# x and the state space parameters laid out by columns ahead of a one-core decoder layer, and the opening's products stepped with x

## The chip, the cores and the metric

The kernel runs on one core of one Trainium2 chip, in one launch. The metric is the device time of that launch in microseconds (us), median of the runs. The core has a matrix engine (TensorE, PE in the rows, whose weight loads stand as PEld), VectorE (DVE), ScalarE (ACT), GpSimd (POOL) and SyncE (SP, which here only issues DMAs). They run their own instruction streams side by side and wait for each other on semaphores. SP and ACT each have a DMA queue, in the rows SPq and ACTq.

## The reference, cut to what matters

One layer over 1024 positions of width 1024: a gated token mixer (a state space branch beside dilated window attention), a LayerNorm, a mixture of 64 experts and a second LayerNorm. Only the opening of the state space branch is touched:

```python
proj = x @ w_in + b_in                        # u is its first 512 columns
lam = complex(lam_re, lam_im); dt = exp(log_dt)[:, None]
lam_bar = exp(lam * dt)                       # 32 groups x 64 states
b_bar = ((lam_bar - 1.0) / lam)[:, :, None] * complex(b_re, b_im)
bu = einsum('blgc,gpc->blgp', u, b_bar)
states = associative_scan(combine, (lam_bar, bu))
y = real(einsum('blgp,gcp->blgc', states, c)) + d_skip * u
```

Inputs are arrays of 32-bit floats. The kernel gets them as tensors in memory, and may lay them out there as it likes ahead of the launch (the weights of the experts already are).

## The kernel before, in words

All of it is in one function, `mixer_input`, which makes five instruction streams (`opening_sync`, `opening_tensor`, `opening_scalar`, `opening_vector`, `opening_pool`) written out by hand; the order in each is the order of the code. What follows the opening (attention, the mixer's end, routing, experts) is not touched.

The products with x need x with its columns on the partitions, as two parts, `xT_hi` and `xT_lo`, whose sum is x: a product is three matmuls (`mm3`, lines 88 to 92), hi by hi, hi by lo and lo by hi. x comes by rows (`x_tok`, eight DMAs of 512 KB, L425). `turn_x(n)` (L490) turns it on PE, four 128x128 blocks at a time into PSUM, in 16 turns; `high(n)` (L578, ACT) copies a turn out as the high part, and `low(n)` (L637, DVE) takes the difference. Eight turns (four of the eight position classes `s`) stand ahead of the products, the other eight and one of `c_rows` (L524) between them, by the table `LATER`.

The u products run in 16 steps n: eight slices k of the weight for the first four classes s, then the eight again for the other four. A step is 4 classes by 3 matmuls (L90 to L92). Its weight slice comes by L422 into one of four raw buffers, ACT makes the high part (`split_hi`, L386), DVE the low (`split_lo`, L626), into one of two buffers each; so `split_hi(n)` waits until step n - 2 has used them. PE waits for the low part of a step, and at k = 0 for all turns of the half. `evacuate(s)` (L631, DVE) adds the bias and frees a bank of PSUM.

Beside this the parameters are made. Four loads on ACT's queue (dt, 56 rows of bias, lam_re, lam_im) are turned on PE after turn 1 (L499, L501) and copied out by ACT (L586, L587: `lam_raw`, `bias_T`). POOL first writes its constants (`cst["write"]`, L131 to L149: the identity and the masks), then waits for `lam_raw` and runs one long chain of small operations (`s5_parameters`, L170 to L258). In order, it hands out a denominator (DVE answers with its reciprocal, L655), the factors (`fac_ready`), the powers (`pow_ready`), and the rest (`par_ready`). DVE uses the factors in six operations (`s5_inputs`, L395 to L397, `b_bar`) and factors of c and the powers in six large ones (`s5_outputs`, steps 0 to 5, L410 to L414, `c_pow`), one after each of the last six `split_lo`.

Behind the last evacuation DVE makes the first `w_stage` (`stage`, L674 to L680), POOL copies `u_stage` (L474), and PE turns both (L535, L537), which opens a loop of eight rounds (`TURNS`) over all engines; L550, L561, L604 to L614 belong to it. PE waits ahead of it for all evacuations, for `cpow_ready` (all six steps of `s5_outputs`) and for `staged`.

Of the kernel before, what the change touches and what calls it, by code (L numbers as in the profile page):

```python
# [302 lines left out]
def mixer_input(nc, m, cst, io, xT_hi, xT_lo, keep, scr, first):  # L303
# [5 lines left out]
    with ExitStack() as stack:  # L309
# [7 lines left out]
        bias_rows = a.sb("bias_rows", [NB_COL, P])  # L317
        u_tok = keep["u_tok"]
        lam_rows = a.sb("lam_rows", [PAIRS, 3, P])
        dt_rows = a.sb("dt_rows", [PAIRS, 2])  # L320
# [3 lines left out]
        c_rows = a.sb("c_rows", [P, 2, 2, P])  # L324
# [21 lines left out]
        ld_x = [m.sem(f"ld_x{j}") for j in range(NT)]  # L346
        ld_dt, dt_ready, ld_lam, lam_copied = (m.sem(n) for n in ("ld_dt", "dt_ready", "ld_lam", "lam_copied"))
        ld_w = [m.sem(f"ld_uw{j}") for j in range(RAW)]
        ld_par, ld_bias = m.sem("ld_par"), m.sem("ld_bias")
        x_turned, x_hi_made, x_lo_made = m.sem("x_turned"), m.sem("x_hi_made"), m.sem("x_lo_made")  # L350
        p_turned, p_copied = m.sem("p_turned"), m.sem("p_copied")
# [11 lines left out]
        x_d = io["x"][0].rearrange("(p s) d -> p s d", s=NT)  # L363
# [9 lines left out]
        ps_bias, ps_lam = ps_u[:, 2, 0, :], ps_u[:, 3, 0, :]  # L373

        N_PAR = 4

        LATER = {0: (8,), 1: (9,), 2: (10,), 3: (11,), 4: (12,), 5: (13, 14), 6: (15,)}
# [10 lines left out]
        def s5_inputs(dve, ch):  # L388

            dve.wait_ge(fac_ready, 1)  # L390
            dve.wait_ge(ld_par, 16 * (2 + 8 + 1))
# [7 lines left out]
        def s5_outputs(dve, ch, step):  # L399
# [6 lines left out]
            if step < 2:  # L406
                if (part, step) == (0, 0):
                    dve.wait_ge(p_copied, N_PAR)
                    dve.wait_ge(pow_ready, 1)
# [8 lines left out]
        def opening_sync(sp):  # L418
# [5 lines left out]
            for s in range(NT):  # L424
                sp.dma_start(x_tok[:, s, :], x_d[:, s, :]).then_inc(ld_x[s], 16)  # L425
                if 2 <= s < 2 + RAW:
                    load_w(s - 2)
            for n in range(RAW, 2 * RAW - 1):
                load_w(n)
            for j, n in enumerate(("ssm_b_re", "ssm_b_im")):  # L430
                sp.dma_start(b_raw[:, j, :, :], io[n][0].rearrange("(a g) n c -> (g n) a c", g=2)).then_inc(ld_par, 16)
            for j, n in enumerate(("ssm_c_re", "ssm_c_im")):
                for half in range(2):
                    for g in range(2):
                        sp.dma_start(c_rows[:, j, half, SSM_N * g:SSM_N * g + SSM_N],
                                     io[n][0, 16 * half + g:16 * half + 16:2].rearrange("a c n -> a c n")).then_inc(ld_par, 16)
# [23 lines left out]
        def opening_pool(pool):  # L460
            cst["write"](pool)
            pool.memset(zeros[:, :], 0.0).then_inc(zero_ready, 1)
            pool.wait_ge(lam_copied, 4)
# [4 lines left out]
            pool.sem_inc(par_ready, 1)  # L468
            for it in range(TURNS):
# [11 lines left out]
        def opening_tensor(pe):  # L481
            pe.wait_ge(cst["ident_ready"], 1)
            def turn_x(n):
                s, h = n // 2, n % 2
                pe.wait_ge(ld_x[s], 16)
                if n >= 4:
                    pe.wait_ge(x_hi_made, n - 3)
                    pe.wait_ge(x_lo_made, n - 3)
                for j in range(4):
                    ins = pe.transpose(ps_x[:, n % 4, P * j:P * j + P],  # L490
                                       x_tok[:, s, 4 * h + j:D:KD], ident[:, :])
                ins.then_inc(x_turned, 1)

            for n in range(NT):
                turn_x(n)
                if n == 1:
                    pe.wait_ge(ld_lam, 16 * 3)
                    pe.wait_ge(dt_ready, 1)
                    pe.transpose(ps_bias[:, 0:NB_COL], bias_rows[:, :], ident[0:NB_COL, 0:NB_COL])  # L499
                    for j in range(3):  # L500
                        ins = pe.transpose(ps_lam[:, 32 * j:32 * j + PAIRS], lam_rows[:, j, :], ident[0:PAIRS, 0:PAIRS])  # L501
                    ins.then_inc(p_turned, 1)
# [2408 lines left out]
```

## Time and profile before

| | us |
|---|---|
| median of 3 runs | 2104.72 |
| lowest and highest run | 2102.4, 2110.13 |
| the profiled execution | 2110.43 |
| its span, first to last instruction | 2108.7 |
| PE busy in the span | 1988.2 (94%) |
| DVE, ACT, POOL busy | 1125.3, 771.8, 536.2 |
| mean granted clock of PE | 0.976 of full |

A row of the timeline gives the start, the time that the instruction or the merged run of instructions took, engine, line, operation, tiles and shapes, and in brackets how long the engine had been idle and what ended that. Two operations of one engine overlap slightly in it, so the distance between starts tells the pace, and the duration the time of a single one. An "x4" is four instructions merged in one row.

### The profile page before, as it was taken

What the parts mean: (1) busy time and instruction counts of PE and PEld (TensorE: products, weight loads), DVE (VectorE), ACT (ScalarE), POOL (GpSimd) and SP (SyncE); (2) the same over time, 40 slices, a digit from 0 to 9 for tenths busy, and PEclk for the clock granted to TensorE, in tenths of its full rate; (3) what the DMA queues carried; (4) which work ended last, traced back from release to release, by engine and by line L of the source; (5) the groups of instructions that cost most, each with busy time, mean ns of one, the idle gap of its engine ahead of it and who ended that gap; (6) DMA issues with size and microseconds to landing.
All of it is one profiled execution on the core that took longest, in us unless ns stands there. A gap on an engine that the chain in (4) does not pass through costs nothing. (4 is left out here: it accounts for less than half of the span.)

```text
span 2108.7 us, 39053 instructions
## 1 busy us (share of the span) xinstructions
PE 1988.2 (94%) x12849; PEld 1722.0 (82%) x12849; DVE 1125.3 (53%) x3371; ACT 771.8 (37%) x1517; POOL 536.2 (25%) x969
## 2 busy tenths in 40 slices
PE   7799999999999889999899989999999999999992
PEld 7778888888988778888687778888888888999881
DVE  5734664556356542322556755555555556666654
ACT  4332553355244431111434023333333333333334
POOL 7155555100023300000100223334433332222120
PEclk9999999999999999999899999999999999999996
DMA  5522132211234421110342399999999999999995
GB/s 166 130 60 65 46 86 71 61 46 46 77 105 127 135 60 40 50 51 9 125 145 80 139 314 321 308 308 315 319 323 320 317 308 372 373 373 340 346 345 175
DMA packets 181200, 390.19 MB, mean 185 GB/s; under 512 B 26553, under 2 KB 121149, under 8 KB 155510
## 3 DMA queue, kind: packets, MB, share of 16 engines
q1 hardware_dynamic: 155568, 317.52, 41.8%
q0 software_dynamic: 25376, 71.46, 15.3%
q8 instruction: 52, 0.85, 0.2%
q14 instruction: 38, 0.31, 0.0%
q10 hardware_dynamic: 166, 0.05, 0.0%
HBM read 330.94 MB, written 64.98 MB: 188 GB/s over the span
## 5 line engine op out<-in xcount | busy, mean ns | idle before, releaser
L2616 PE MATMUL ps_gu<-xe,w_raw 128*128 128x144 f32 (+4 forms) x4224 | 524.8, 285 | 0.0
L2616 PEld LDWEIGHTS ps_gu<-xe,w_raw 128*128 128x128 f32 x4224 | 513.1, 191 | 0.2
L2663 ACT ACTIVATE w_hi<-w_raw 128x1024 fp32r<-128x1024 f32 x132 | 132.1, 1048 | 190.3 <-DMA w_raw<-in_exp_w_down 186.6
L2715 DVE TENSOR_TENSOR w_lo<-w_raw,w_hi 128x1024 fp32r<-128x1024 f32 x132 | 155.5, 1219 | 77.8 <-ACT w_hi L2663 77.7
L2570 POOL DMA_INDIRECT scr_acc<-y_main,out_idx x66 | 102.5, 1554 | 306.4 <-ACT y_main L2692 260.2
L1147 ACT ACTIVATE w_raw_first<-w_raw_first,o_stage 128x128 f32<-128x128 f32 (+1 forms) x192 | 86.4, 450 | 199.7 <-DVE o_stage L1095 198.9
L2692 ACT ACTIVATE y_main<-ps_ye,gate 128x512 f32<-128x512 f32 (+2 forms) x132 | 90.8, 688 | 130.6 <-PE ps_ye L92 130.6
L2565 POOL DMA_INDIRECT scr_acc<-y_rest,out_idx x36 | 58.2, 1618 | 233.6 <-ACT y_rest L2689 233.6
L90 PE MATMUL ps_ye<-w_hi,e_h_hi 128*128 128x512 f32 (+2 forms) x264 | 110.9, 420 | 5.2 <-DVE e_h_lo L2742 5.2
L2668 ACT ACTIVATE xe<-ps_gu 128x512 f32<-128x512 f32 (+2 forms) x66 | 38.4, 582 | 184.3 <-PE ps_gu L2595 184.3
L1820 DVE TENSOR_SCALAR e_sel<-e_slots,e_place 128x256 bf16<-128x256 bf16 (+1 forms) x536 | 104.3, 274 | 0.3 <-issue 0.2
L91 PE MATMUL ps_ye<-w_lo,e_h_hi 128*128 128x512 f32 (+2 forms) x264 | 103.4, 392 | 0.0
L92 PE MATMUL ps_ye<-w_hi,e_h_lo 128*128 128x512 f32 (+2 forms) x264 | 103.3, 391 | 0.0
L1804 POOL DMA_INDIRECT x_main<-scr_x,idx x66 | 71.2, 1079 | 69.7 <-issue 48.0
L90 PE MATMUL ps_mixer<-v_w_hi,xT_hi 128*128 128x512 f32 x192 | 81.2, 423 | 6.3 <-DVE v_w_lo L866 4.2
L1046 PEld LDWEIGHTS ps_mixer<-merged,w_raw_first 128*128 128x128 f32 x560 | 78.3, 192 | 10.3 <-ACT w_raw_first L1156 1.8
L1046 PE MATMUL ps_mixer<-merged,w_raw_first 128*128 128x64 f32 x560 | 85.7, 261 | 1.1 <-DVE w_raw_first L1103 1.1
L1305 POOL TENSOR_TENSOR o_stage<-o_stage,att_wts 128x512 f32<-128x512 f32 x8 | 8.8, 1098 | 298.0 <-DVE att_wts L1295 298.0
L1108 DVE COPY o_stage<-ps_mixer 128x64 f32<-128x64 f32 x192 | 42.4, 221 | 76.6 <-PE ps_mixer L1046 76.4
L1839 DVE TENSOR_TENSOR e_idx_f<-ps_xt,e_neg_slot 128x2 f32<-128x2 f32 x64 | 10.2, 159 | 133.2 <-PE ps_xt L1830 122.3
L866 DVE TENSOR_TENSOR v_w_lo<-v_w_raw,v_w_hi 128x512 fp32r<-128x512 f32 x48 | 33.7, 703 | 88.6 <-ACT v_w_hi L862 88.6
L90 PE MATMUL ps_mixer<-xT_hi,w_hi_first 128*128 128x512 f32 x192 | 78.3, 408 | 0.0
(465 smaller groups left out, 4760.0 us busy)
## 6 DMA issues: line engine op xcount, KB each, us to landing
w_raw<-in_exp_w_gate SPq DMA_DIRECT2D x66, 1024.0 KB
w_raw<-in_exp_w_up SPq DMA_DIRECT2D x66, 1024.0 KB
w_raw<-in_exp_w_down SPq DMA_DIRECT2D x66, 1024.0 KB
w_raw_first<-in_w_in SPq DMA_DIRECT2D x24, 512.0 KB
v_w_raw<-in_w_in SPq DMA_DIRECT2D x48, 256.0 KB
merged<-in_x SPq DMA_DIRECT2D x14, 512.0 KB, 4.3
scr_att<-o_stage SPq DMA_DIRECT2D x16, 264.0 KB, 2.9
att_prev<-scr_att SPq DMA_DIRECT2D x16, 264.0 KB, 3.3
```

Source lines behind the costliest of these rows:

```text
L90: eng.matmul(out, lh, rh, start=first, stop=False, skip_group_check=True)
L91: eng.matmul(out, lh, rl, start=False, stop=False, skip_group_check=True)
L92: return eng.matmul(out, ll, rh, start=False, stop=last, skip_group_check=True)
L1046: ins = pe.matmul(ps_o[:, w % 2, 0:DH], probs_T[:, w % 2, P * j:P * j + P], v_cur[:, kb, P * hp + DH * h2:P * hp + DH * h2 + DH], start=(j ...
L1147: act.activation(probs[:, w % 2, 0:n], probs[:, w % 2, 0:n], ACT.Exp, scale=-1.0, bias=o_stage[:, blk, at + 1:at + 2], accum_out=o_stage[: ...
L1804: pool.indirect_dma_start(out=self.x_main[j][0:rows, :], out_offset=None, in_=self.x_rows[0], in_offset=bass.IndirectOffsetOnAxis(ap=self. ...
L1820: ins = dve.tensor_scalar(self.sel[:, s, 0:slots], self.slots[:, 0:slots], self.place[:, s:s + 1], None, ALU.is_equal)
L2570: pool.indirect_dma_start(out=acc_rows[0], out_offset=bass.IndirectOffsetOnAxis(ap=out_idx[j][0:rows, 0:1], axis=0), in_=y_main[j][0:rows, ...
L2616: ins = pe.matmul(ps_gu[:, 2 * w + c, 0:width], w3(raw[j][w])[:, k, P * c:P * c + P], xT[:, k, 0:width], start=(k == 0), stop=(k == KD - 1))
L2663: act.activation(piece_of(hi[j], piece), piece_of(raw[j][DOWN], piece), ACT.Copy).then_inc(hi_made, 1)
L2692: act.activation(y_main[j][0:rows, 512 * half:512 * half + 512], ps_y[0:rows, half, :], ACT.Copy, scale=gate[j][0:rows, 0:1]).then_inc(y_e ...
L2715: tt(piece_of(lo[j], piece), piece_of(raw[j][DOWN], piece), piece_of(hi[j], piece).bitcast(F32), ALU.subtract).then_inc(lo_made, 1)
```

## The change

`kernel` now hands in further arrays or others in their place, laid out ahead of the launch: `x_columns` (x turned), `b_in_columns`, and lam, log_dt, B and C by states. The opening then has no transposes of x, of the parameters or of c. Line by line:

- x comes by columns, still eight DMAs of 512 KB, slice k in place of class s. `high(k)` and `low(k)` work on one slice of 128x1024 from SBUF, eight each in place of 16 of 128x512 from PSUM. Step n of the products (n below 8) needs slice n alone: the weights' first loads go ahead of x's, one by one.
- ACT's queue has five loads straight into `lam_raw` and `bias_T` (two of them 64 rows of 64 bytes; 128 rows of 64 bytes for each part of lam; 128 rows of 224 bytes), and SP's two of B and two of C in place of two and eight.
- POOL writes its zeros, runs the chain of the parameters, and only then the constants, the identity among them, for which PE waits behind the products.
- DVE takes the reciprocal after `split_lo(10)`, `s5_inputs` after `split_lo(13)`, step 0 of `s5_outputs` after `split_lo(14)`, steps 1 and 2 after the last, then the last four evacuations, then steps 3 to 5.

```diff
-        LATER = {0: (8,), 1: (9,), 2: (10,), 3: (11,), 4: (12,), 5: (13, 14), 6: (15,)}
+        LAM, PAR = 16 * 5, 16 * 5
...
-            for s in range(NT):
-                sp.dma_start(x_tok[:, s, :], x_d[:, s, :]).then_inc(ld_x[s], 16)
-                if 2 <= s < 2 + RAW:
-                    load_w(s - 2)
+            for k in range(KD):
+                if k < RAW:
+                    load_w(k)
+                sp.dma_start(x_tok[:, k, :], x_d[:, k, :]).then_inc(ld_x[k], 16)
...
         def opening_pool(pool):
-            cst["write"](pool)
             pool.memset(zeros[:, :], 0.0).then_inc(zero_ready, 1)
-            pool.wait_ge(lam_copied, 4)
+            pool.wait_ge(ld_lam, LAM)
...
             s5_parameters(pool, pool_ch, t, par)
             pool.sem_inc(par_ready, 1)
+            cst["write"](pool)
...
+            for g in range(2):
+                act.dma_start(lam_raw[SSM_N * g:SSM_N * g + SSM_N, 2, :],
+                              io["ssm_log_dt_pairs"][g:g + 1, :].broadcast_to((SSM_N, PAIRS))).then_inc(ld_lam, 16)
+            act.dma_start(lam_raw[:, 0, :], io["ssm_lam_re_states"][:, :]).then_inc(ld_lam, 16)
+            act.dma_start(lam_raw[:, 1, :], io["ssm_lam_im_states"][:, :]).then_inc(ld_lam, 16)
+            act.dma_start(keep["bias_T"][:, :], io["b_in_columns"][:, :]).then_inc(ld_lam, 16)
+
+            def high(k):
+                act.wait_ge(ld_x[k], 16)
+                act.activation(xT_hi[:, k, :], x_tok[:, k, :], ACT.Copy).then_inc(x_hi_made, 1)
+
+            for n in range(2 * KD):
+                if n < KD:
+                    high(n)
+                split_hi(act, n)
...
+            for n in range(2 * KD):
+                if n < KD:
+                    low(n)
                 if n == KD + 1:
                     dve.wait_ge(ld_bias, 16)
                     for s in range(2):
                         evacuate(s)
                 split_lo(n)
...
                 if n == KD + 1:
                     for s in range(2, 4):
                         evacuate(s)
-                if n == KD + 1:
+                if n == 10:
+                    dve.wait_ge(den_ready, 1)
+                    dve.reciprocal(rden[:, :], scratch[:, 11, :]).then_inc(rden_ready, 1)
+                if n == 13:
                     s5_inputs(dve, ch)
-                if n > KD + 1:
-                    s5_outputs(dve, ch, n - KD - 2)
+                if n == 14:
+                    s5_outputs(dve, ch, 0)
+            for step in (1, 2):
+                s5_outputs(dve, ch, step)
             for s in range(4, NT):
                 evacuate(s)
+            for step in (3, 4, 5):
+                s5_outputs(dve, ch, step)
```

What stands in a row at two places, before and with the change.

ScalarE at the start of the program, before (`xT_hi` are the high parts of x, `w_hi_first` those of the weight, `lam_rows` and `lam_raw` the parameters):

```order
L568 DMA dt_rows<-in_ssm_log_dt 16x2
L569 DMA bias_rows<-in_b_in 56x128
L570 DMA lam_rows<-in_ssm_lam_re 16x128
L571 DMA lam_rows<-in_ssm_lam_im 16x128
L573 ACT_TABLE_LOAD
L573 ACTIVATE lam_rows<-dt_rows 16x128
L578 ACTIVATE xT_hi<-ps_x 128x512 x2
L586 ACTIVATE lam_raw<-ps_u 128x16 x3
L587 ACTIVATE bias_T<-ps_u 128x56
L578 ACTIVATE xT_hi<-ps_x 128x512 x4
L386 ACTIVATE w_hi_first<-w_raw_first 128x512 x2
```

ScalarE at the same place with the change:

```order
L527 DMA lam_raw<-in_ssm_log_dt_pairs 64x16 x2
L529 DMA lam_raw<-in_ssm_lam_re_states 128x16
L530 DMA lam_raw<-in_ssm_lam_im_states 128x16
L531 DMA bias_T<-in_b_in_columns 128x56
L535 ACT_TABLE_LOAD
L535 ACTIVATE xT_hi<-merged 128x1024
L377 ACTIVATE w_hi_first<-w_raw_first 128x512
L535 ACTIVATE xT_hi<-merged 128x1024
```

The first high part of the weight moved from behind six turned pieces of x and the parameters' copies to behind one slice of x.

VectorE from the last operation of `s5_inputs` to the first `w_stage`, before (`merged` from `ps_u` is an evacuation, 2304 wide operations are steps of `s5_outputs`):

```order
L626 TENSOR_TENSOR w_lo_first<-w_raw_first,w_hi_first 128x512
L410 TENSOR_TENSOR merged<-c_col,s_pow_re 128x2304
L626 TENSOR_TENSOR w_lo_first<-w_raw_first,w_hi_first 128x512
L410 TENSOR_TENSOR states<-c_col,s_pow_im 128x2304
L626 TENSOR_TENSOR w_lo_first<-w_raw_first,w_hi_first 128x512
L412 TENSOR_TENSOR c_pow<-merged,states 128x2304
L626 TENSOR_TENSOR w_lo_first<-w_raw_first,w_hi_first 128x512
L410 TENSOR_TENSOR merged<-c_col,s_pow_im 128x2304
L626 TENSOR_TENSOR w_lo_first<-w_raw_first,w_hi_first 128x512
L410 TENSOR_TENSOR states<-c_col,s_pow_re 128x2304
L626 TENSOR_TENSOR w_lo_first<-w_raw_first,w_hi_first 128x512
L414 SCALAR_TENSOR_TENSOR c_pow<-merged,states 128x2304
```

VectorE at the same place with the change:

```order
L388 TENSOR_TENSOR b_bar<-merged,states 128x256
L568 TENSOR_TENSOR w_lo_first<-w_raw_first,w_hi_first 128x512
L400 TENSOR_TENSOR merged<-c_col,s_pow_re 128x2304
L568 TENSOR_TENSOR w_lo_first<-w_raw_first,w_hi_first 128x512
L400 TENSOR_TENSOR states<-c_col,s_pow_im 128x2304
L402 TENSOR_TENSOR c_pow<-merged,states 128x2304
L573 TENSOR_TENSOR merged<-ps_u,bias_u 128x512 x4
L400 TENSOR_TENSOR merged<-c_col,s_pow_im 128x2304
L400 TENSOR_TENSOR states<-c_col,s_pow_re 128x2304
L404 SCALAR_TENSOR_TENSOR c_pow<-merged,states 128x2304
L613 TENSOR_TENSOR w_prod<-s_rpow_re,b_bar 128x256
```

One large step still stands between two low parts of the weight, where there were five; two stand behind the last low part and three behind the evacuations.

## Rows read from the trace of the kernel before

**Rows 1.** The timeline at the start, all engines: start us, duration us, instruction, idle before
```profile
0.80 1.35 SPq L425 DMA_DIRECT2D merged<-in_x  x3
2.29 0.44 ACTq L571 DMA_DIRECT2D lam_rows<-in_ssm_lam_im  x1
2.76 1.28 ACT L573 ACT_TABLE_LOAD   x1 [2.76 <-issue]
...
4.93 1.94 PE L490 MATMUL ps_x<-ident,merged 128*128 128x128 f32 x8 [4.93 <-DMA merged<-in_x]
7.88 0.35 PE L499 MATMUL ps_u<-ident,bias_rows 56*128 56x56 f32 x1 [1.01 <-DMA lam_rows<-in_ssm_lam_im]
...
9.22 0.28 POOL L170 TENSOR_SCALAR lam_scratch<-lam_raw 128x16 f32<-128x16 f32 x1 [2.99 <-ACT bias_T L587]
...
18.29 0.79 PE L90 MATMUL ps_u<-w_hi_first,xT_hi 128*128 128x512 f32 x1 [4.47 <-DVE xT_lo L637]
```

**Rows 2.** The timeline behind the products, where the rounds begin
```profile
79.28 1.08 PE L535 MATMUL ps_u<-ident,u_stage 128*128 128x128 f32 x4 [4.64 <-DVE w_stage L680]
...
81.28 0.62 POOL L474 COPY u_stage<-merged 128x512 f32<-128x512 f32 x1 [4.00 <-PE ps_u L537]
...
86.06 0.61 POOL L474 COPY u_stage<-merged 128x512 f32<-128x512 f32 x1 [4.16 <-PE ps_x L537]
...
90.17 0.61 POOL L474 COPY u_stage<-merged 128x512 f32<-128x512 f32 x1 [3.50 <-PE ps_u L537]
...
94.07 0.62 POOL L474 COPY u_stage<-merged 128x512 f32<-128x512 f32 x1 [3.28 <-PE ps_x L537]
```

**Rows 3.** The timeline of DVE: inputs, the last low part, and what stands behind it
```profile
51.32 0.42 DVE L395 TENSOR_TENSOR merged<-b_raw,s_fac_re 128x256 f32<-128x256 f32 x1
...
53.48 0.43 DVE L397 TENSOR_TENSOR b_bar<-merged,states 128x256 f32<-128x256 f32 x1
...
70.56 0.69 DVE L626 TENSOR_TENSOR w_lo_first<-w_raw_first,w_hi_first 128x512 fp32r<-128x512 f32 x1
71.17 2.55 DVE L414 SCALAR_TENSOR_TENSOR c_pow<-merged,states 128x2304 f32<-128x2304 f32 x1
73.88 2.48 DVE L631 TENSOR_TENSOR merged<-ps_u,bias_u 128x512 f32<-128x512 f32 x4 [0.16 <-DVE c_pow L414]
...
78.61 0.41 DVE L680 TENSOR_TENSOR w_stage<-w_prod 128x256 f32<-128x256 f32 x1
```

**Rows 4.** Traffic from 0 to 20 us in 40 slices, and the queues in it
```profile
GB/s 0 0 0 82 115 238 361 336 426 434 406 412 409 375 415 401 397 385 418 414 389 381 406 438 381 402 406 418 401 410 401 123 0 102 283 381 295 4 0 0
q10 hardware_dynamic: 166, 0.05, 1.0%
```

**Rows 5.** Groups of one form over the span: count, busy us, mean ns, idle before
```profile
L944 ACT ACTIVATE w_hi_first<-w_raw_first 128x1024 fp32r<-128x1024 f32 x11 | 11.5, 1046 | 0.0
L951 DVE TENSOR_TENSOR k_w_lo<-w_raw_first,k_w_hi 128x1024 fp32r<-128x1024 f32 x12 | 14.6, 1218 | 1.1 <-ACT k_w_hi L944 1.1
```

**Rows 6.** The timeline of ACT: high parts of the weight, steps 2, 13 and 14
```profile
23.77 0.63 ACT L386 ACTIVATE w_hi_first<-w_raw_first 128x512 fp32r<-128x512 f32 x1 [7.22 <-PE ps_u L92]
...
62.19 0.63 ACT L386 ACTIVATE w_hi_first<-w_raw_first 128x512 fp32r<-128x512 f32 x1 [2.31 <-PE ps_u L92]
65.14 0.63 ACT L386 ACTIVATE w_hi_first<-w_raw_first 128x512 fp32r<-128x512 f32 x1 [2.31 <-PE ps_u L92]
```

**Rows 7.** Stretches of 1 us: busy us by engine (count), granted clock, DMA share, GB/s
```profile
5.00:6.00 1.00, 1.00 (x5) 1.00 (x6) 0.00 (x0) 0.00 (x0) 0.73 (x3) 1.00 1.01 409
...
22.00:23.00 1.00, 1.00 (x4) 0.82 (x3) 0.00 (x0) 0.00 (x0) 0.72 (x3) 0.50 0.00 0
```

**Rows 8.** The timeline of POOL in the parameters' chain: behind the reciprocal, and the last powers
```profile
40.94 0.52 POOL L173 TENSOR_TENSOR lam_scratch<-lam_scratch,lam_raw 128x16 f32<-128x16 f32 x2 [0.42 <-DVE rden L655]
...
49.33 0.33 POOL L250 TENSOR_TENSOR s_pow_im<-pow_scratch 128x64 f32<-128x64 f32 x1
```

**Rows 9.** The timeline of PE: eight transposes in a row between two steps
```profile
41.02 1.05 PE L490 MATMUL ps_x<-ident,merged 128*128 128x128 f32 x8
```

## What the change does to the time: the prediction

> **What bounds the kernel now.** PE is busy for 94% of the span, but the change touches only the first 80 us, so the views to read are the timeline of that stretch and, in it, what ended each idle time. I read first when PE comes to its first product, then what it waits for behind the last one, then that engine's queue backwards, and last what feeds the start.
>
> The first product starts at 18.29 [rows 1]. Ahead of it PE has turned half of x, and it waited 4.47 us for the last low part. So the start of the products is set by the turns and by ACT and DVE, which carry them out of PSUM piece by piece; only the first turn waited for a load (4.93).
>
> Behind the products PE stands idle for 4.64 us until 79.28, and what ends that is DVE's first `w_stage` [rows 2]. DVE's queue has no gap there: the last low part at 70.56, a step of `s5_outputs` at 71.17 (2.55 us), four evacuations from 73.88 (2.48), `w_stage` until 79.02 [rows 3]. The reader is to see that the end of the opening is DVE's: from its last `split_lo` to PE's restart are 79.28 - 70.56 = 8.72 us, whatever PE does meanwhile. Everything later hangs on that restart.
>
> **The start.** With the change PE needs slice 0 of x and of the weight, both split. Before, the first 512 KB of x had passed by about 3.9 us (the slices of the traffic summed) and PE saw them land at 4.93, 1.0 us later [rows 1, 4]. Now 256 KB of weight go ahead, and 786 KB have passed by 4.5 us, so slice 0 is there at about 5.5. ACT is free by then: its last issue ends at 2.73 and the table load takes 1.28 [rows 1]; one issue more makes 4.5. Then ACT takes 1.05 for 128x1024, DVE 1.22 [rows 5], the weight's slice 0.63 and 0.69 [rows 6, 3]: 5.5 + 1.05 + 1.22 + 0.69 is 8.5, and two handovers of 0.1 make **8.7** for the first product, 9.6 earlier than 18.29. Bounds: 8.0, were slice 0 there at 4.9 as before, and 10.5, if small rows on ACT's queue and the weight hold it up by 1.8.
>
> Later slices don't bind. The last of eight x slices and four weight slices has passed at 15.5 us, where the traffic falls off [rows 4], and PE wants slice 1 only after a step at half clock.
>
> **The pace of the products.** Step 0 ran at half clock: the granted clock is 0.50 in the stretch at 22 us [rows 7], and the step took from 18.29 to the slot of ACT at 23.77, 5.2 us when its start is taken off; a full-speed step is 2.95 (65.14 less 62.19) [rows 6]. I keep 5.2 for one step. The turns between the steps go (36 transposes of x and c; eight take about 1.05 [rows 9]), some 4.7 us in all. Per step ACT needs 1.05 + 0.63 and DVE 1.22 + 0.69, both below 2.95, so they hide. Step 8 waits for evacuations behind `split_lo(9)`: 0.63 + 0.69 + 0.62 + handovers is 2.1 us after its start, when two classes (1.5) are done: 0.65, as before. The end of step 11 is then 8.7 + 5.2 + 10 x 2.95 + 3.6 = 47.0, and the end of the products 47.0 + 4 x 2.95 = **58.8**, some 16 us earlier than now.
>
> **What PE can't keep.** From `split_lo(13)` on, DVE is full. It starts 0.75 after step 11, at 47.75. Then, in paces from one start to the next: the low part 0.61, `s5_inputs` 2.6 (51.32 to 53.9), low part 0.61, step 0 of `s5_outputs` 2.6, which brings `split_lo(15)` to 54.2. PE wants that part at 55.85, so PE doesn't stall. From here the tail of before, 8.72, is longer by four steps of `s5_outputs` that used to lie between the low parts, 4 x 2.6 = 10.4 (all durations [rows 3]). PE restarts at 54.2 + 8.72 + 10.4 = **73.3**, against 79.28: 6.0 earlier. PE then idles from 58.8 to 73.3, 14.5 us where it was 4.64. The early start and the turns are worth 16 us on PE; ten are handed back in DVE's queue.
>
> **POOL's chain** starts at 9.22 and writes the last powers at 49.66; the reciprocal kept it 0.42 [rows 1, 8]. Now it starts when five loads of small rows have landed, with the constants behind its end instead of ahead. Before, the small loads, 166 packets beside the stream of x, were there at 7.88, 5.1 us after the last issue. The new ones are 512 rows. From below: 3.2, the end of the last issue now, plus 4.1, what the first x took from its issue to its use [rows 1]: 7.3. From above: 166 packets over 16 engines are 10 for each, 512 are 32; if each waits for one 4 KB packet of x (0.16 us at 400 GB/s over 16 engines), 22 more cost 3.5: 3.2 + 5.1 + 3.5 = 11.8. I take 9, near the row of before, since the first loads start at the same time. The denominator is then out at 40.2 and DVE asks at 8.7 + 31 = 39.7, so nobody waits for long; the powers come at 49.5, and step 0 of `s5_outputs` wants them at 51.6. So 2.1 us of slack cover it, up to a start at 11.1; at 11.8 it costs 0.7. Behind the powers the chain has 20 small operations at some 0.3, until 55.5, then the constants, which fitted ahead of 9.22 before and so end by 64.7. The first `u_stage` follows them within 1 us (its evacuations end at 62.8), and PE wants it and the identity at 73.3. Moving the constants costs nothing, with 8 us of cover.
>
> The Trainium skill, "DMA: Bandwidth & Descriptors", section "Queues, rings and completion order", says that an engine takes the queues in turn, a packet from each, and its Specifications ask for 512 bytes or more per run for full rate, against rows of 64 bytes here. The 5.1 us under load agree with turns; what 64-byte rows do on ACT's queue no row of before shows. By that page the start would lie near the upper bound.
>
> **SP** issues four loads of parameters in place of ten, and the zeros and `first.load` go out some 17 us earlier, in DVE's tail; c's stores come 12 us earlier. Nobody on the path waits for them: nothing. **The rounds** behind the restart are unchanged. The first ran in 4.78 us at half clock (81.28 to 86.06), a later one in 3.90 (90.17 to 94.07) [rows 2], and PE restarts cold in both kernels. If the clock rises a round sooner or later, that is 0.9 either way.
>
> **The sum.** 9.6 from the start, 4.7 from the turns, about 1.7 from low parts that no longer come late, less ten on DVE: -6.0. On the profiled execution 2110.4 - 6.0 = 2104.4. That execution lies 5.7 above the median of the runs, near the highest, so the change is applied to the median: 2104.72 - 6.0 = **2098.7**.
>
> **Rivals.**
>
> *The engine is at full clock at once.* The record reads 1.00 in the stretch at 5 us [rows 7], when nothing had run. Then step 0 takes 2.95, the whole follows 2.2 earlier, POOL's slack is just used up, and the time is 2096.5. Against it: eight transposes there took 1.94 [rows 1], and eight in the middle 1.05 [rows 9], so the first ran at half the pace. Chance 0.08.
>
> *The start hangs on landings.* Slice 0 lands near 7.3 with small rows beside it, or POOL's chain starts at 12 to 13 and DVE waits for the powers 1 to 2 us. 1.5 to 2.5 of the gain go: 2101. For it: loads took 5.1 us under load. Chance 0.14.
>
> *POOL's chain becomes the bound and the kernel slower.* If the small rows land only as the streams of x and weight run out, at 15.5 and a completion on top, and the 64-byte rows take more, POOL starts at 18 or later. From the start to the powers it needs 40.4 us; each us beyond 11.1 is one on the restart, and from 17.1 on the gain is used up. A start at 20 gives +3: 2107.7. Against it: small loads beside the same stream were there at 7.88. Chance 0.04.
>
> *It is not the path.* The 6 us are swallowed later, since some later stage waits for something that doesn't depend on the opening: 2104.7. Against it: no load behind the opening is issued other than behind its semaphores. Chance 0.05.
>
> *More than the sum.* The rounds run quieter, since c's stores no longer lie beside them and the clock rises a round earlier: up to 1 us for each of three early rounds, with the early bound of the start 10 in all, 2094. Chance 0.07. The forecast has 0.62.
>
> **The numbers.** The cases lie between 2094 and 2108, and the runs of before spread from 2102.4 to 2110.1, so a median of few runs can be 3 off. The range 2092 to 2106 leaves out the slow POOL case and the ends. 0.5% is 10.5 us, about what a measurement of this kernel can tell from no change; the forecast is 0.3%. Faster by more needs the last rival and a lucky median: 0.13. Slower by more needs POOL to start near 27: 0.02. Within: 0.85.
>
> **What would show it.** PE's first product near 8.7; step 1 at full pace; the reciprocal near 40 with little waiting; DVE without a gap from about 47.7 to 73; no row of PE between 59 and 73; the first `w_stage` again as what ends that. A gap of DVE ahead of the first 2304 wide operation, put down to POOL, would show the landing rival. The sum is wrong if DVE's large operations stretch beside POOL's constants, or if a stage behind 120 us changes its length.

## The result, and the profile after

The changed kernel is slower, where 6 us less had been forecast: 2113.34 us (five runs, 2112.92 to 2116.55) against 2103.73 in the same comparison, a ratio of 1.0039 with an interval of 1.0021 to 1.0056. A second comparison on other occasions gave 2110.63 against 2105.11, ratio 1.0026 (1.0014 to 1.0038). By the medians it costs 9.6 and 5.5 us, 0.3 to 0.5% of the time, and both intervals leave out 1. The profiled execution took 2113.34, its span 2111.6. The profiled execution of before, at 2110.43, lies near the top of its runs, so two whole profiles say little beside each other here. What is compared between single executions are places of the opening: PE's restart repeats within 0.3 us, the reciprocal within 0.5 (see the experiments).

The timeline at the start, changed kernel (columns as in [rows 1]):

```profile
3.15 0.63 ACTq L531 DMA_DIRECT2D bias_T<-in_b_in_columns  x1
8.82 0.82 PE L90 MATMUL ps_u<-w_hi_first,xT_hi 128*128 128x512 f32 x1 [8.82 <-DVE w_lo_first L568]
...
10.64 0.85 POOL L170 TENSOR_SCALAR lam_scratch<-lam_raw 128x16 f32<-128x16 f32 x1 [9.63 <-DMA bias_T<-in_b_in_columns]
```

The start came as forecast: first product at 8.82 instead of 18.29. POOL's chain starts at 10.64, when the last of the five small loads has landed, later than the 9 taken and inside the bound of 11.8.

The timeline of DVE, which answers to [rows 3]:

```profile
39.87 0.69 DVE L568 TENSOR_TENSOR w_lo_first<-w_raw_first,w_hi_first 128x512 fp32r<-128x512 f32 x1 [2.08 <-ACT w_hi_first L377]
49.41 0.25 DVE L593 RECIPROCAL rden<-lam_scratch 128x16 f32<-128x16 f32 x1 [8.85 <-POOLq L226]
49.58 1.24 DVE L568 TENSOR_TENSOR w_lo_first<-w_raw_first,w_hi_first 128x512 fp32r<-128x512 f32 x2
56.44 0.69 DVE L568 TENSOR_TENSOR w_lo_first<-w_raw_first,w_hi_first 128x512 fp32r<-128x512 f32 x1 [5.62 <-ACT w_hi_first L377]
...
60.60 2.56 DVE L400 TENSOR_TENSOR merged<-c_col,s_pow_re 128x2304 f32<-128x2304 f32 x1
...
81.85 0.62 DVE L619 TENSOR_TENSOR w_stage<-w_prod 128x256 f32<-128x256 f32 x1
```

DVE stands in front of the reciprocal for 8.85 us, until POOL has the denominator. The low part that PE waits for stands behind it, PE's late step then costs DVE another 5.62 at 56.44, and step 0 of `s5_outputs` starts at 60.60. It could hardly have started sooner, since POOL's powers are there only at 59.6. From there to the end of `w_stage` (81.85 + 0.62 = 82.47) it is 21.9 us, with no gap over 0.3.

The timelines of PE and of POOL at the end of the opening, and two stretches of 1 us (columns as in [rows 7]):

```profile
44.59 0.41 PE L92 MATMUL ps_u<-w_hi_first,xT_lo 128*128 128x512 f32 x1
50.26 0.82 PE L90 MATMUL ps_u<-w_hi_first,xT_hi 128*128 128x512 f32 x1 [5.27 <-DVE w_lo_first L568]
...
83.12 1.09 PE L493 MATMUL ps_u<-ident,u_stage 128*128 128x128 f32 x4 [15.67 <-POOL u_stage L461]
```

```profile
81.77 0.43 POOL L149 TENSOR_SCALAR_AFFINE_SELECT mask_band<-mask_band 128x256 bf16<-128x256 bf16 x1
82.36 0.61 POOL L461 COPY u_stage<-merged 128x512 f32<-128x512 f32 x1 [0.17 <-POOL mask_band L149]
...
94.43 0.62 POOL L461 COPY u_stage<-merged 128x512 f32<-128x512 f32 x1 [3.91 <-PE ps_u L495]
```

```profile
44.00:45.00 1.00, 1.00 (x5) 0.67 (x3) 0.00 (x0) 0.00 (x0) 0.77 (x3) 1.00 0.00 0
52.00:53.00 1.00, 1.00 (x3) 0.75 (x3) 0.00 (x0) 0.00 (x0) 0.69 (x6) 0.50 0.27 100
```

PE stops at 45 for 5.3 us, since the low part behind the reciprocal is late, and runs step 11 at half clock: the granted clock is 0.50 at 52 us, and from its first product at 50.26 to its twelfth at 55.15 it takes 4.9 us, where the full-speed pace of 2.95 for twelve makes 2.7 for these eleven distances. It restarts at 83.12, 3.84 us later than 79.28 [rows 2] and 9.8 later than the 73.3 of the prediction. What ends the wait now is POOL's `u_stage`, which stood behind the constants. Behind the restart the first round takes 4.78 us as before, the second 4.5 (89.90 to 94.43) instead of 4.1 [rows 2].

Where POOL's time went is seen by laying its rows beside DVE's. The kernel before, DVE and then POOL:

```profile
28.96 1.17 DVE L637 TENSOR_TENSOR xT_lo<-ps_x,xT_hi 128x512 fp32r<-128x512 f32 x1 [0.36 <-ACT xT_hi L578]
31.41 0.69 DVE L626 TENSOR_TENSOR w_lo_first<-w_raw_first,w_hi_first 128x512 fp32r<-128x512 f32 x1 [1.29 <-ACT w_hi_first L386]
```

```profile
29.05 0.20 POOL L170 TENSOR_SCALAR lam_scratch<-lam_scratch 128x16 f32<-128x16 f32 x1
29.34 0.22 POOL L173 TENSOR_TENSOR lam_scratch<-lam_scratch 128x16 f32<-128x16 f32 x1
29.64 0.27 POOL L170 TENSOR_SCALAR lam_scratch<-lam_scratch 128x16 f32<-128x16 f32 x1
...
31.64 0.59 POOL L170 TENSOR_SCALAR lam_scratch<-lam_scratch 128x16 f32<-128x16 f32 x1
```

The changed kernel, DVE and then POOL:

```profile
22.06 1.23 DVE L578 TENSOR_TENSOR xT_lo<-merged,xT_hi 128x1024 fp32r<-128x1024 f32 x1 [0.26 <-ACT xT_hi L535]
...
71.49 2.63 DVE L400 TENSOR_TENSOR merged<-c_col,s_pow_im 128x2304 f32<-128x2304 f32 x1
```

```profile
22.29 1.06 POOL L193 CAST lam_bits<-lam_scratch 128x16 int32<-128x16 f32 x1
...
59.10 0.50 POOL L250 TENSOR_TENSOR s_pow_im<-pow_scratch 128x64 f32<-128x64 f32 x1
...
60.69 2.55 POOL L255 COPY s_rpow_im<-s_pow_im 128x16 f32<-128x16 f32 x1
...
71.66 0.30 POOL L134 MEMSET mask_band<- 128x256 bf16 x1
71.92 0.24 POOL L136 IOTA parity<- 128x128 f32 x1
72.25 2.02 POOL L139 TENSOR_SCALAR parity<-parity 128x128 f32<-128x128 f32 x1
74.35 2.85 POOL L140 TENSOR_SCALAR parity<-parity 128x128 f32<-128x128 f32 x1
```

What these rows show is that a POOL operation which usually takes 0.2 to 0.3 us ends when DVE's ends: 22.29 + 1.06 = 23.35 beside 22.06 + 1.23 = 23.29, and 60.69 + 2.55 = 63.24 beside 60.60 + 2.56 = 63.16. In the kernel before, the same happened beside `split_lo`, both of whose operands are in SBUF (31.64, 0.59 for an operation of 0.27), but not beside the low part of x, which took one from PSUM: three operations pass at their usual pace from 29.05. The change takes x from SBUF (`merged` in the rows) for that low part. Two operations that only write pass: a memset and an iota at 71.66 and 71.92 take 0.30 and 0.24 beside the DVE operation that runs from 71.49 to 74.12, and the first one that reads, at 72.25, ends at 74.27. DVE is held too, when POOL was first: its last `w_stage` operation starts at 81.85 beside POOL's of 81.77 to 82.20 and takes 0.62, where it takes 0.41 alone [rows 3].

The lengths of the chain, from POOL's first operation to DVE's reciprocal, are 38.8 us (10.64 to 49.41) and before 31.4 (9.22 to 40.60). Seven of the eight low parts of x run beside it; the first ends before it starts.

### The profile page after: what moved, and what is told of

Same layout as the page of the kernel before. It is cut to its first block and busy times, and to the rows that moved or that the text cites. A ratio compares the mean times of both kernels' runs of the same rounds, so it can differ in the third digit from the quotient of the medians.

```text
span 2111.6 us, 38866 instructions
## 1 busy us (share of the span) xinstructions
PE 1978.2 (94%) x12777; PEld 1714.1 (81%) x12777; DVE 1118.2 (53%) x3363; ACT 763.7 (36%) x1500; POOL 559.1 (26%) x969
## 5 line engine op out<-in xcount | busy, mean ns | idle before, releaser
L1743 POOL DMA_INDIRECT x_main<-scr_x,idx x66 | 73.3, 1110 | 71.2 <-issue 65.9
```

The lines of the kernel that those rows point to most:

```text
L1743: pool.indirect_dma_start(out=self.x_main[j][0:rows, :], out_offset=None, in_=self.x_rows[0], in_offset=bass.IndirectOffsetOnAxis(ap=self. ...
```

## The experiments

Theory A: a DVE operation with two operands in SBUF holds a POOL operation that reads SBUF for as long as it runs. The low parts of x have become such operations, so POOL's chain stretches, and DVE's tail hangs on the powers. In each kernel below I read first the chain's start, the reciprocal and the restart. The restart repeats: 83.12 and 82.86 in two executions of the changed kernel, 79.28 and 79.47 in two of the instructions of before. So does the chain's length: 38.8 and 38.6 us, 31.4 and 31.8.

**The low parts with one operand from PSUM**, in the changed kernel:

```diff
-                dve.tensor_tensor(xT_lo[:, k, :], x_tok[:, k, :], xT_hi[:, k, :].bitcast(F32), ALU.subtract).then_inc(x_lo_made, 1)
+                for j in range(2):
+                    cols = slice(512 * j, 512 * j + 512)
+                    ins = dve.tensor_tensor(xT_lo[:, k, cols], ps_x[:, j, :], xT_hi[:, k, cols].bitcast(F32), ALU.subtract)
+                ins.then_inc(x_lo_made, 1)
```

> The changed kernel, but the eight low parts of x are each taken as two 128x512 subtractions of which one operand stands in PSUM (banks set to zero), as before the change; the real x is left out of the low parts, the rest of the work is the same. Read: the time from the first operation of POOL's parameter chain to the reciprocal (38.8 us with the change, 31.4 before) and PE's restart behind the products (83.12 with the change). Theory A, VectorE operations with both operands in SBUF hold up POOL: the stretch goes, the reciprocal comes 31 to 33 us after the chain's start, DVE waits 1 to 3 us ahead of it instead of 8.85, and PE restarts 6 to 8 us earlier, near 76; the time falls by some 6 to 8 us against the changed kernel. Theory B, POOL is slowed by the denser DMA traffic and ACT's reads from SBUF: the stretch stays, 38 us, restart at 83. Theory C, any busy DVE slows POOL: the stretch stays too.

POOL, DVE and PE of that kernel:

```profile
10.65 0.30 POOL L170 TENSOR_SCALAR lam_scratch<-lam_raw 128x16 f32<-128x16 f32 x1 [9.65 <-DMA bias_T<-in_b_in_columns]
```

```profile
43.46 0.25 DVE L600 RECIPROCAL rden<-lam_scratch 128x16 f32<-128x16 f32 x1 [3.92 <-POOLq L226]
```

```profile
77.57 1.09 PE L493 MATMUL ps_u<-ident,u_stage 128*128 128x128 f32 x4 [16.64 <-POOL u_stage L461]
```

The chain is 32.8 us long, 6.0 less, though DVE is as busy and the loads are the same. The wait ahead of the reciprocal falls to 3.92, not to the 1 to 3 expected, and PE restarts 5.5 us earlier. The theories that the chain is held by DMA traffic or ACT, or by any busy DVE, are refuted: both had it stay at 38. The restart is 1.6 later than the 76 of theory A, since it waits for POOL again, behind the constants. Its whole time, 2093.83, isn't used: with other low parts the tokens go to other experts, and the expert stage has other work (the profile has 1408 of its matmuls in the form 128x144, where the changed kernel has 1536).

**The same operand from SBUF in the kernel before**, the reverse:

```diff
-                dve.tensor_tensor(xT_lo[:, 4 * h:4 * h + 4, s:L:NT], ps_x[:, n % 4, :].rearrange("p (k t) -> p k t", k=4),
+                dve.tensor_tensor(xT_lo[:, 4 * h:4 * h + 4, s:L:NT], x_tok[:, s, 512 * h:512 * h + 512].rearrange("p (k t) -> p k t", k=4),
```

> The kernel before with one operand changed: the sixteen low parts of x take their first operand from x in SBUF (unturned, so the low parts are not those of x) instead of from PSUM; nothing else moves. Theory A: POOL's chain stretches here too. It starts at 9.2; 31.4 us to the reciprocal become 37 to 42, since each 1.1 us operation now holds POOL up by up to 0.9; DVE waits for it, s5_inputs and the powers come 6 to 9 us later, and PE restarts 5 to 9 us later than 79.28; the time rises by 5 to 9 us. Theories B and C: nothing moves by more than 1 us.

The timelines of this kernel:

```profile
8.87 0.30 POOL L170 TENSOR_SCALAR lam_scratch<-lam_raw 128x16 f32<-128x16 f32 x1 [2.64 <-ACT bias_T L587]
```

```profile
49.07 0.25 DVE L655 RECIPROCAL rden<-lam_scratch 128x16 f32<-128x16 f32 x1 [8.77 <-POOLq L226]
```

```profile
86.80 1.09 PE L535 MATMUL ps_u<-ident,u_stage 128*128 128x128 f32 x4 [4.70 <-DVE w_stage L680]
```

One operand moved, and the chain is 40.2 us instead of 31.4, DVE waits 8.77, PE restarts 7.5 later. That is the cause put into the kernel before. Its time, 2108.23 against 2104.75, rose by 3.5 us where 5 to 9 had been expected; it too has other work in the experts, so it isn't used either way.

**Constants first**, in the changed kernel:

```diff
         def opening_pool(pool):
+            cst["write"](pool)
             pool.memset(zeros[:, :], 0.0).then_inc(zero_ready, 1)
...
             pool.sem_inc(par_ready, 1)
-            cst["write"](pool)
```

> The changed kernel with POOL's constants ahead of the chain again. POOL has nothing to do until the loads land (10.64), and the constants took 5.2 us before. Theory A: the chain starts and runs as in the changed kernel; only the end differs, the first u_stage stands no longer behind constants that are held up by the large VectorE operations, so the restart of PE falls back on w_stage (82.47) and comes 0.3 to 0.8 us earlier: the same time within 1 us. Rival D, the constants behind the chain are what makes the kernel slower: the restart moves to 79 or earlier, 4 us or more.

The timelines of this kernel (each row names its engine):

```profile
10.28 1.07 POOL L170 TENSOR_SCALAR lam_scratch<-lam_raw 128x16 f32<-128x16 f32 x1 [4.05 <-DMA bias_T<-in_b_in_columns]
```

```profile
81.68 1.09 PE L493 MATMUL ps_u<-ident,u_stage 128*128 128x128 f32 x4 [14.80 <-DVE w_stage L619]
```

The chain starts 0.36 earlier and is as long (the reciprocal at 49.14), and what PE waits for is DVE's `w_stage`. The restart gains 1.44 us, more than the 0.8 allowed and far from a gain of 4, which it would take if the constants' place were the cause. The time, 2112.07 (ratio to before 1.0035, 1.0018 to 1.0051), lies between the two medians of the changed kernel, so it can't show a gain of this size. Part of the 1.44 is the chain's earlier start; the rest, about 0.9, is what placing the constants behind the chain cost, where the prediction had nothing.

**One load for the chain's parameters**, in the changed kernel:

```diff
-        LAM, PAR = 16 * 5, 16 * 5
+        LAM, PAR = 16, 16 * 5
...
-            for g in range(2):
-                act.dma_start(lam_raw[SSM_N * g:SSM_N * g + SSM_N, 2, :],
-                              io["ssm_log_dt_pairs"][g:g + 1, :].broadcast_to((SSM_N, PAIRS))).then_inc(ld_lam, 16)
-            act.dma_start(lam_raw[:, 0, :], io["ssm_lam_re_states"][:, :]).then_inc(ld_lam, 16)
-            act.dma_start(lam_raw[:, 1, :], io["ssm_lam_im_states"][:, :]).then_inc(ld_lam, 16)
-            act.dma_start(keep["bias_T"][:, :], io["b_in_columns"][:, :]).then_inc(ld_lam, 16)
+            act.dma_start(lam_raw[:, :, :], io["ssm_lam_states"].rearrange("p (j a) -> p j a", j=3)).then_inc(ld_lam, 16)
+            act.dma_start(keep["bias_T"][:, :], io["b_in_columns"][:, :]).then_inc(ld_bT, 16)
```

> The changed kernel with lam_re, lam_im and dt laid out as one array, so that POOL waits for one load of 128 rows of 192 bytes, issued first, and no longer for bias_T. Theory A: the chain starts near 4.5 instead of 10.64 and stretches as before, 38 to 40 us, so the reciprocal comes at 43 to 44 and DVE waits 3 us instead of 8.85; the powers come at 53.5, and all behind them is 6 us earlier: PE restarts at 77, the time is 5 to 6 us below the changed kernel, some 2 below the kernel before. Rival E, landing was not what set the chain's start: start near 9, nothing changes by more than 1.5 us.

The timelines of this kernel (each row names its engine):

```profile
4.13 0.30 POOL L170 TENSOR_SCALAR lam_scratch<-lam_raw 128x16 f32<-128x16 f32 x1 [3.13 <-DMA lam_raw<-in_ssm_lam_states]
```

```profile
44.42 0.25 DVE L589 RECIPROCAL rden<-lam_scratch 128x16 f32<-128x16 f32 x1 [4.59 <-POOLq L226]
55.19 2.56 DVE L400 TENSOR_TENSOR merged<-c_col,s_pow_re 128x2304 f32<-128x2304 f32 x1 [1.75 <-POOLq L252]
```

```profile
78.52 1.09 PE L493 MATMUL ps_u<-ident,u_stage 128*128 128x128 f32 x4 [16.62 <-POOL u_stage L461]
```

The chain starts 6.5 us earlier and takes 40.3, and everything behind moves by 4.6 to 5.4: the restart is 4.6 earlier (78.52, 1.5 later than expected, once more behind the constants). So, with the chain this long, the late landing of the five loads costs some 5 us of the restart as well. The time is 2107.88, 5.5 below the first median of the changed kernel and 2.8 below the second. Ratio to before: 1.0013 (0.9998 to 1.0028), where 2 us below before had been expected.

**The reciprocal later in DVE's queue**, in the changed kernel:

```diff
-                if n == 10:
+                if n == 12:
```

> The changed kernel with VectorE's reciprocal after split_lo(12) instead of after split_lo(10), so that DVE no longer stands in front of two low parts of the weight while it waits for POOL's denominator (8.85 us, which held PE for 5.4 us and let its clock fall). Theory A, POOL's chain sets DVE's tail: the denominator still comes at 49, the powers at 58 to 59, PE restarts between 82 and 83.5 as in the changed kernel (83.12), and the time is the same within 1.5 us, though PE loses its stop at 45. Rival F, PE's stop and its steps at half clock are what costs: the restart comes 4 to 8 us earlier.

The timelines of this kernel (each row names its engine):

```profile
50.34 0.25 DVE L593 RECIPROCAL rden<-lam_scratch 128x16 f32<-128x16 f32 x1 [4.90 <-POOLq L226]
60.45 2.56 DVE L400 TENSOR_TENSOR merged<-c_col,s_pow_re 128x2304 f32<-128x2304 f32 x1 [3.84 <-POOLq L252]
```

```profile
83.78 1.08 PE L493 MATMUL ps_u<-ident,u_stage 128*128 128x128 f32 x4 [14.44 <-POOL u_stage L461]
```

DVE now waits 4.90 for the denominator and 3.84 for the powers, in another place, and PE restarts at 83.78, no earlier, even 0.3 beyond the 83.5 expected. The time is 2110.33 beside 2110.63 of the changed kernel in the same comparison. PE's stop at 45 is gone, but later ones came in its place (1.32, 2.14 and 3.82 us ahead of 51.19, 56.67 and 63.82), so this kernel doesn't show what PE would gain without stops. What it shows is that the powers alone keep step 0 back to 60.45, where it stood at 60.60: taking PE's stop at 45 away gains nothing, since chain and powers are late either way.

**The kernel before with the further inputs in memory, unread.** The medians of the first changed kernels lay 4 to 6 us above what their restarts explain, so I tried whether the further tensors in memory do it.

```diff
+    laid["x_columns"] = laid["x"][0].T
+    laid["b_in_columns"] = laid["b_in"][0].reshape(NB_COL, P).T
...
+    for name, value in laid.items():
```

> The kernel before, instruction for instruction, with the six rearranged inputs of the change added as further tensors in memory that nothing reads. The changed kernel and the two made from it with the same inputs restart PE 3.8, 2.4 and -0.8 us against the kernel before, but their medians lie 8.3, 7.3 and 2.7 above it, some 4 us more than the restart explains. Theory G, the place of the other tensors in memory makes that difference: this kernel is 3 to 5 us slower than the one before. Theory H, placement has no part in it: the same within 1.5 us, and the rest is from the work behind the opening or is the spread of the runs.

The time is 2104.39, ratio 1.0000 (0.9985 to 1.0014), the restart at 79.47: they don't. Its profiled execution took 2104.19 with the same instructions as before's 2110.43.

**The changed kernel again.**

> The changed kernel once more, beside the same runs of the kernel before. Its profiled execution tells how far the restart and later places of one execution repeat: restart at 83.1 within 0.3, later stages within 3 us. Time 8 us above the kernel before if the first measurement holds, 4 us if the restart is all.

The restart was at 82.86. The median is 5.5 above before instead of 9.6, so 1.7 us lie beyond the restart's 3.8 where the first comparison had 5.8. Some 0.4 of it is the second round. The same difference, median less restart, is 4.9 with constants first, 3.9 with one load and 0.7 with the later reciprocal, and the runs don't tell why. One contribution may stand in a late stage, where the granted clock falls for a while. These are the stretches from 720 to 760 us, in turn before, changed, changed again, constants first; the clock is the number ahead of the last two:

```profile
720.00:760.00 40.00, 37.14 (x176) 30.31 (x174) 18.31 (x28) 16.95 (x29) 5.54 (x5) 0.96 0.23 62
```

```profile
720.00:760.00 40.00, 35.86 (x151) 29.13 (x152) 16.93 (x35) 15.13 (x25) 5.75 (x5) 0.83 0.30 79
```

```profile
720.00:760.00 40.00, 36.33 (x166) 29.79 (x167) 17.56 (x37) 16.57 (x28) 5.77 (x5) 0.91 0.30 79
```

```profile
720.00:760.00 40.00, 36.70 (x180) 30.39 (x181) 19.41 (x40) 18.61 (x31) 5.76 (x5) 1.00 0.30 78
```

The clocks are 0.96, 0.83, 0.91 and 1.00. A mean of 0.83 over 40 us is 13.6 us at half clock, 0.96 is 3.2; by an estimate, with matmuls back to back, that would be some 5 us between the first two. But constants first has 1.00 there and the same high median (its profiled execution, 2104.02, is its fastest run), so single executions can't settle a difference of a few us.

**A version that uses theory A.** ACT copies slices 1 to 7 of x to PSUM as well; one load; the masks written behind POOL's copies of u, only the identity ahead of them; DVE's steps placed by the chain's new times.

```diff
+        FROM_SBUF = 1
...
+                    act.activation(ps_x[:, 2 * (k % 2):2 * (k % 2) + 2, :],
+                                   x_tok[:, k, :].rearrange("p (a b) -> p a b", a=2), ACT.Copy).then_inc(x_hi_made, 1)
...
+                x_in = two(x_tok[:, k, :]) if k < FROM_SBUF else ps_x[:, 2 * (k % 2):2 * (k % 2) + 2, :]
+                dve.tensor_tensor(two(xT_lo[:, k, :]), x_in, two(xT_hi[:, k, :].bitcast(F32)), ALU.subtract).then_inc(x_lo_made, 1)
...
-                if n == 10:
+                if n == 9:
                     dve.wait_ge(den_ready, 1)
...
-                if n == 13:
+                if n == 11:
                     s5_inputs(dve, ch)
+                if n > 11:
+                    s5_outputs(dve, ch, n - 12)
...
-            for step in (3, 4, 5):
+            for step in (4, 5):
                 s5_outputs(dve, ch, step)
```

> A version made to use theory A: one load for the chain's parameters as in the kernel with one load; ACT copies slices 1 to 7 of x to PSUM as well, so that seven of the eight low parts have an operand there; POOL's masks are written in the loop's shadow and only the identity ahead of it; DVE's reciprocal stands after split_lo(9), s5_inputs after 11, and steps 0 to 3 of s5_outputs after 12 to 15. Theory A: chain start 4.1, reciprocal at 37 to 38, powers at 47 to 49, then 22.7 us of DVE until the first w_stage and PE's restart near 70 to 72, 8 us ahead of the kernel before; ACT's load per step (1.05 + 1.05 + 0.63) just fits in 2.95. The time falls by 8 us against the kernel before, or by 4 if the unexplained part of the changed kernels stays. Rival: the chain takes 40 us here too, and the restart is at 77 or later.

The timelines of this kernel (each row names its engine):

```profile
4.11 0.30 POOL L174 TENSOR_SCALAR lam_scratch<-lam_raw 128x16 f32<-128x16 f32 x1 [3.11 <-DMA lam_raw<-in_ssm_lam_states]
```

```profile
38.06 0.25 DVE L604 RECIPROCAL rden<-lam_scratch 128x16 f32<-128x16 f32 x1 [0.52 <-POOLq L230]
48.68 2.56 DVE L405 TENSOR_TENSOR merged<-c_col,s_pow_re 128x2304 f32<-128x2304 f32 x1 [2.10 <-POOLq L256]
```

```profile
71.56 1.09 PE L499 MATMUL ps_u<-ident,u_stage 128*128 128x128 f32 x4 [9.67 <-DVE w_stage L628]
```

The chain takes 33.9 us, the restart is 7.7 earlier than before, and the time is 2096.61 (five runs) against 2105.11: ratio 0.9965 (0.9952 to 0.9977). All of this is as expected, and of the kernels that do the whole work it is the only one faster than the kernel before.

**The same version without the copies** (all eight low parts from SBUF):

```diff
-        FROM_SBUF = 1
+        FROM_SBUF = KD
```

> The version with the copies to PSUM, with those copies taken away: all eight low parts of x are taken with both operands in SBUF again, all else as in that version (one load, masks in the loop's shadow, DVE's earlier places). Theory A: chain start 4.1; the reciprocal at 44 to 45 instead of 38, DVE waits 5 to 7 us for it behind split_lo(9); the powers at 54 to 55; PE restarts at 77 to 78.5 instead of 71.56, and the time is 5 to 7 us above that version, 1 to 2 below the kernel before. If instead the single load and the order made that version's gain, the restart stays below 73.

The timelines of this kernel (each row names its engine):

```profile
4.03 0.30 POOL L174 TENSOR_SCALAR lam_scratch<-lam_raw 128x16 f32<-128x16 f32 x1 [3.03 <-DMA lam_raw<-in_ssm_lam_states]
```

```profile
43.86 0.25 DVE L604 RECIPROCAL rden<-lam_scratch 128x16 f32<-128x16 f32 x1 [6.64 <-POOLq L230]
```

```profile
77.11 1.09 PE L499 MATMUL ps_u<-ident,u_stage 128*128 128x128 f32 x4 [8.85 <-DVE w_stage L628]
```

The chain takes 39.8 us again (4.03 to 43.86), DVE waits 6.64, and the restart is 5.5 later. The time is 2104.99, 8.4 above the version with the copies, where 5 to 7 had been expected (8.2, when each is taken against the kernel before of its own comparison); ratio to before 1.0002 (0.9990 to 1.0014). Both versions do the same arithmetic on the same values, so here the whole time counts: 7 us of extra work on ACT (seven copies of 1.0) bring 5.5 us at the restart and 8.4 in the median.

## Why the prediction was wrong

**What bounds the kernel: right.** The opening ends with DVE's queue, and the rest of the kernel moves with PE's restart. From step 0 to the end of `w_stage` the prediction has 21.4 (73.3 less 51.6, less 0.26 until PE starts); it was 21.9.

**The start: right.** 8.7 forecast, 8.82 measured. Step 0 at half clock and the pace of 2.95 held, so the rival of a full clock at once fell. The stop at step 8 cost 1.0 by the pace (34.97 to 38.94 instead of 2.95), not 0.65.

**ACT and DVE hide under PE: right as a sum, wrong in what it left out.** 1.22 + 0.69 us a step do fit into 2.95. But DVE's operations stand beside POOL's too, and there they don't hide.

**POOL's chain is where it failed.** The prediction gave it its old length, 40.4 us from the start to the powers, and asked only when it starts. It started 1.6 later than taken, still within the slack, and took 49.0: 38.8 to the reciprocal instead of 31.4, and 9.9 from POOL's next operation at 49.74 to the powers, where it took 8.7 before. The powers came at 59.6, not 49.5, and step 0 of `s5_outputs` at 60.60, not 51.6: 9.0 late. (In the changed kernel DVE's own queue reaches it there by way of PE's late step; with the reciprocal moved, the powers alone start it at 60.45.) With 0.4 more in DVE's tail, where its small operations wait for POOL's constants, and 0.4 more until PE starts, since POOL's `u_stage` stands behind them, that is the 9.8 by which the restart was missed. The two operand experiments, one in each direction, show that 6.0 and 8.8 us of chain hang on where one operand of the low parts stands.

**The rival that came true had the wrong cause.** It named this place and its price (each us beyond 11.1 is one on the restart, the gain used up at 17.1) but let only the landing make the chain late. A landing at 10.64 and a chain some 8.5 longer are as good as a start at 19. It got 0.04 because the only cause looked at was unlikely; the duration of the chain should have had bounds of its own, since what runs beside it changed.

**The trace of before had it.** POOL's rows beside `split_lo` were long (0.59 for 0.27), beside the low part of x they were not. The prediction priced the low part by DVE's time alone ([rows 5], taken where no chain of POOL hung on it). By the row of 0.59, eight operations of 1.22 us could have been bounded at 0 to 9.8 us of chain. An estimate from that upper bound, less 2.1 of slack, is a restart at 81.0, beyond 79.28.

The Trainium skill states the rule in "SBUF — State Buffer", section "Who interferes with whom": a DVE instruction with two SBUF inputs contends with a GpSimd instruction that reads SBUF, not with one that only writes it. Its section "Terms" has the pair of ports that the two share exclusive and held for the full instruction. The rows above agree: 1.06 beside 1.23, 2.55 beside 2.56, and 0.30 and 0.24 for the memset and the iota. It speaks against this change, and the prediction weighed a rule on small loads instead.

**Moving the constants: not free.** The 8 us of cover were counted with the old chain; as it was, the constants stood beside DVE's large steps (2.85 us for one of 0.66) and took 11.2 us, from 71.03 to 82.20, instead of some 5. The prediction had feared the reverse, that DVE's large operations stretch beside them; they took at most 2.63 instead of 2.55. Putting the constants back gained 1.4 us at the restart, some 0.9 of it by their place.

**From the restart to the time.** 3.8 us at the restart, 5.5 and 9.6 in two medians. The version with the copies moved 7.7 at the restart and 8.5 in the median. The mechanism carries the sign and, of the second median, most of the size; 1.7 to 5.8 us of the changed kernel lie beyond the restart, and but for the 0.4 of the second round they are not explained.

## What to carry to other kernels

When a change turns an operand of VectorE from PSUM to SBUF, each such operation with both operands in SBUF may stop a GpSimd operation that reads SBUF for its whole length; look for a GpSimd chain beside it, and bound that chain's length anew, not only its start. If another engine has time, a copy into PSUM can buy the chain back. And where a wait for a late engine stands in a queue matters less than when the late value comes: moving the reciprocal moved the stalls and not the end.

## What was not expected of the hardware

- How fully a small GpSimd operation is held: beside a VectorE operation with both operands in SBUF it ends within 0.2 us of that one's end, whether that takes 1.23 or 2.56, where 0.2 is usual. With one operand in PSUM, operations pass at 0.20 to 0.27.
- Five loads of small rows on ACT's queue, the last issued by 3.78, were all there only at 10.6 beside the stream of x and weight. One load of 128 rows of 192 bytes, issued at 0.80, was there at 4.1.
- Two executions of the same instructions differed by 6 us (2110.43 and 2104.19), with PE's restart the same within 0.2: a few us in the total of a single profile say little on a change of this size.
